# Convolution taps of tile 4 ahead of the first mean's product in a hybrid decoder trunk

## The edit

TensorE, at tile 6: the taps of tile 4 are issued ahead of the product of ones with `YA`, not behind it. VectorE: tile 4 is written to `Y` after the scaling of tile 7's gate and ahead of the scaling of tile 7's value, not at the end of tile 6. Each instruction is kept; only two places in the order change. `LN_FIRST` is 4, `LAG` is 2.

```diff
@@ TensorE
                 if m == 1:
                     pe.wait_ge(bias_landed, 32)
                     pe.matmul(PS[6][0:HEADS, 0:WINDOW], RELB[:], OHOT[:], start=True, stop=True).then_inc(bias_mm, 1)
+                if m >= LAG:
+                    conv_taps(m - LAG)
                 if m == LN_FIRST + LAG:
                     pe.wait_ge(first_sum, LN_FIRST - 1)
                     pe.wait_ge(rows_done, 1)
                     pe.matmul(PS[6][:, 0:W], ONES, YA[:], start=True, stop=True).then_inc(mean_mm, 1)
-                if m >= LAG:
-                    conv_taps(m - LAG)
@@ VectorE
                 scaled(m, 0, TG, CG, gate_right, gate_scaled)
+                if m == LN_FIRST + LAG + 1:
+                    conv_tile(LN_FIRST)
                 dve.wait_ge(tile_mm, 2 * m + 2)
...
                     lo_of_chunk(SPLIT_AT[m])
-                if m >= LAG:
+                if m >= LAG and m - LAG != LN_FIRST:
                     conv_tile(m - LAG)
```

## The computation

```python
def conformer_conv(x, ...):                     # layer 0; then a squared-ReLU MLP,
    h = rms_norm(x, norm_g)                     # layer 1 (attention), and another MLP
    a, gate = split(h @ w_in + b_in)
    u = a * sigmoid(gate)
    u = depthwise_causal_conv(u, dw, width=31) + dw_b
    u = silu(layer_norm(u, ln_g, ln_b))         # mean and variance over 1024 channels
    return u @ w_out + b_out
```

## Where the time went without the edit

| | |
|---|---|
| time, median of 3 runs | 355.66 us (355.2 to 356.83) |
| profiled execution | 355.63 us, span of its slowest core (core 1) 353.8 us |
| spans of the eight cores | 350.0 to 353.8 us |
| TensorE matmul busy, core 1 | 336.9 us, 95% of the span |
| VectorE / ScalarE / GpSimd busy | 187.3 / 149.8 / 82.4 us |
| chain that ended last | TensorE 73%, DMA 13%, VectorE 5%, issue 3%, ScalarE 3% |

### Its profile

How to read it: one execution, slowest core, us unless ns; L and a number is a source line. 1 busy time by engine, 2 the same in 40 slices (tenths; PEclk the granted TensorE clock), 3 DMA queues, 4 the chain that set the end, 5 groups by cost and what they waited for, 6 DMA issues and landing times.

```text
span 353.8 us, 6015 instructions; the slowest of 8 cores (350.0 to 353.8 us)
## 1 busy us (share of the span) xinstructions
PE 336.9 (95%) x2444; PEld 275.1 (78%) x2444; DVE 187.3 (53%) x298; ACT 149.8 (42%) x254; POOL 82.4 (23%) x92
## 2 busy tenths in 40 slices
PE   1999998898999999999999999999999999999995
PEld 1998887676999999999999999999949733333331
DVE  1574788233566899889887757566147500101000
ACT  2642433143645666666765363635046712211000
POOL 0143235634100586433446000101020000000000
PEclk9999999899999999999999999999999999999999
DMA  7969966756999999975996748384999999999992
GB/s 153 344 178 199 257 206 187 190 152 184 299 344 344 345 342 342 381 245 183 252 360 232 257 157 308 133 333 133 307 330 341 339 349 349 337 351 350 340 346 80
DMA packets 20091, 96.06 MB, mean 271 GB/s; under 512 B 2352, under 2 KB 8416, under 8 KB 9312
## 3 DMA queue, kind: packets, MB, share of 16 engines
q1 hardware_dynamic: 18256, 94.23, 80.6%
q10 hardware_dynamic: 1776, 1.42, 1.9%
q0 software_dynamic: 32, 0.02, 0.0%
HBM read 91.78 MB, written 0.29 MB: 260 GB/s over the span
## 4 chain that ended last, share of the span: by engine, by line
PE 73%; DMA 13%; DVE 5%; issue 3%; ACT 3%; SPq 1%; POOL 0%; ACTq 0%; DVEq 0%; POOLq 0%
PE bank L451 30%; PE bank L453 13%; DMA w_raw<-in_w_all 11%; PE bank L467 11%; PE bank L428 10%; PE bank L479 3%; DMA w_raw_in_hi<-in_w_all 2%; ACT w_hi L736 2%; DVE gate_scaled L993 1%; DVE w_lo L952 1%; PE bank L674 1%; SPq L363 1%; PE bank L651 1%; PE bank L680 1%; DVE rstd L983 0%
## 5 line engine op out<-in xcount | busy, mean ns | idle before, releaser
L952 DVE TENSOR_TENSOR w_lo<-w_raw,w_hi 128x1024 fp32r<-128x1024 f32 x74 | 92.2, 1274 | 29.6 <-ACT w_hi L736 29.5
L736 ACT ACTIVATE w_hi<-w_raw 128x2048 fp32r<-128x2048 f32 x37 | 70.7, 1910 | 21.0 <-PE bank L453 17.3
L451 PE MATMUL bank<-operand,w_hi 128*128 128x384 f32 x256 | 73.8, 362 | 0.0
L451 PE MATMUL bank<-hidden,w_hi 128*128 128x384 f32 x256 | 73.5, 360 | 0.0
L453 PE MATMUL bank<-hidden,w_lo 128*128 128x192 f32 x256 | 64.3, 251 | 0.0
L453 PE MATMUL bank<-operand,w_lo 128*128 128x192 f32 x256 | 63.9, 250 | 0.0
L453 PEld LDWEIGHTS bank<-hidden,w_lo 128*128 128x128 f32 x256 | 49.0, 191 | 0.0
L453 PEld LDWEIGHTS bank<-operand,w_lo 128*128 128x128 f32 x256 | 48.8, 191 | 0.0
L451 PEld LDWEIGHTS bank<-hidden,w_hi 128*128 128x128 f32 x256 | 48.1, 188 | 0.0
L451 PEld LDWEIGHTS bank<-operand,w_hi 128*128 128x128 f32 x256 | 48.0, 187 | 0.0
L1246 POOL TENSOR_TENSOR hidden<-relu_squared,hidden 128x192 fp32r<-128x192 f32 x32 | 32.7, 1032 | 59.4 <-ACT hidden L809 59.4
(11 more groups left out here) (197 smaller groups left out, 413.2 us busy)
## 6 DMA issues: line engine op xcount, KB each, us to landing
w_raw<-in_w_all SPq DMA_DIRECT2D x68, 1024.0 KB, 11.8
w_raw_in_lo<-in_w_all SPq DMA_DIRECT2D x7, 1024.0 KB, 17.7
w_raw_in_hi<-in_w_all SPq DMA_DIRECT2D x7, 1024.0 KB, 15.2
stack<-glu SPq DMA_DIRECT2D x30, 110.0 KB, 3.6
w_raw_in_residual<-in_w_all SPq DMA_DIRECT2D x2, 1024.0 KB, 22.9
w_raw_in_hi<-in_w_all SPq DMA_DIRECT2D x4, 256.0 KB, 7.1
residual<-in_x_t SPq DMA_DIRECT2D x4, 222.0 KB, 7.0
squares<-bias_scratch ACTq DMA_DIRECT2D x2, 384.0 KB, 8.5
```

The costliest lines, as they stand in the source:

```text
L451: pe.matmul(bank[:, 0:2 * width], wh[:, kk, js], operand.rearrange("p h t -> p (h t)"), start=start, stop=False)
L736: act.activation(hi_of(c)[:], raw(c)[:], ACT.Copy).then_inc(w_hi_done, 1)
L952: ins = dve.tensor_tensor(out=lo_of(c)[:, cols], in0=raw(c)[:, cols], in1=hi_of(c)[:, cols].bitcast(F32), op=ALU.subtract)
```

## On the chip

The edit hardly moved the run time (-0.38%).

| | before | changed |
|---|---|---|
| median of all executions | 356.53 us | 355.44 us |
| profiled execution | 355.63 us | 355.90 us |
| spans of the eight cores in it | 350.0 to 353.8 us, mean 352.2 | 349.6 to 354.1 us, mean 351.6 |

The ratio of the changed kernel to the kernel before is 0.9962, 95% interval 0.9946 to 0.9977 (disturbed executions, some 20 us longer, are left out of it): 0.38% faster, or 1.35 us of 355.66 us, which makes 354.3 us. The interval reaches past 0.5% on one side. The two profiled executions alone do not show the gain: each has one core that lost time, and the time is that core's.

What follows compares the result with a forecast made beforehand. TensorE was taken to bound this stretch. Core 1 would gain 2.4 us of wait plus about 1 us of taps, 3.4 us, but core 7 then ends last: 355.66 - 1.5, about 354.2 us, range 353.0 to 355.7.

Steps and rivals of the forecast that it cites:

- The gap and what fills it: TensorE after tile 6's product, core 1: tile 4's taps, ready, fill the 2.4 us wait; the sum is ready when they end.
- The clock: Tile 4's taps on core 1: about 1 us gained if the clock stays up; they took 3.89 us at 0.71.
- The shift reaches the end: From tile 7's product to the last weights: all hangs on TensorE releasing buffers, so core 1's 3.4 us should reach the end.
- Nothing given back: Before tile 7's gate: GpSimd's later subtractions (2.38 us) still end in time; VectorE's moved 0.42 us write falls where it waits anyway.
- the strongest way to the other side: Tile 7's gate: later mean delays subtractions and squares; output about 1 us later on cores hardly waiting, 356.7 us; slower 0.06.
- Which core ends last: At the kernel's end: core 7, waiting only 0.4 us, would end at 352.3 us and become the slowest.
- The sum of 1.5 us: Whole kernel: gain in the slowest core's span, core 1's 353.8 us before against core 7's 352.3 us after.

## Review

### Why the prediction was right, and where two of its steps missed

**The main cause.** Before the change TensorE stood still for 0.35 to 2.42 us (1.14 us in the mean of the eight cores) between tile 6's product and the mean's product, until GpSimd had finished the first sum. Tile 4's taps, 2.74 us of work that was ready, now fill that gap, and the wait is gone on seven cores and 0.18 us on the eighth. That the wait is the cause is shown from both sides. With TensorE's taps moved and VectorE's write left alone the kernel took 0.9959 of the time before, as with the whole change (0.9962); with the write moved alone, 1.0001. With neither moved, but the sum finished ahead of GpSimd's 1.9 us of diagonals, it took 0.9968, and no core waited. With the sum made some 1.2 us later it took 1.0059 in the old order and 0.9975 in the new one (on another chip, each against the kernel before there).

**The gap and what fills it: right.** The forecast was that stack, diagonals and bank are ready when tile 6's product ends, and that the sum is ready when the taps end. On core 1 the taps began right behind the product at 61.4 us, the sum ended at 63.44 us and was taken up at 64.14 us.

**The clock: right for core 1, and part of the gain.** The forecast gave core 1 about 1 us for taps that run at the full clock. They took 2.74 us against 3.89 us, with a granted clock of 1.00 against 0.71. The lower level of 1.2 GHz did not follow each wait: with VectorE's write moved alone, the clock stayed at 1.00 behind a wait of 2.15 us. It seems to matter to the slowest core above all. Over 29 executions the kernel before had 1.45 cores each with a mean clock under 0.9955, and in 16 of them the slowest core was such a one; the kernel with the taps moved alone had 0.56 over 9 executions on the same chip. The slowest core's span fell from 354.8 to 353.3 us (medians), the mean of all cores only from 352.1 to 351.5 us. So a gain in the slowest core of about 1.5 us stands on a mean gain of 0.6 us. How much of the difference is the clock's is not shown: no run holds the clock fixed.

**The shift reaches the end: right.** From the start of tile 7's taps to the end of the kernel the eight cores needed 273.8 us before and 273.9 us after. Weights stream at over 330 GB/s in the last quarter of the profile (but for its last slice), but the places they go to are given free by TensorE, so that stream moves with it.

**Nothing given back: missed.** The forecast had the later mean cost nothing, since the subtractions end ahead of tile 7's gate. They do, by 0.3 us, but behind them GpSimd builds tile 7's diagonals, and those now fall on VectorE's scaling of tile 7's gate. Timeline of core 5 before, GpSimd and VectorE: first tile 6's diagonals and scaled gate, then tile 7's.

```profile
60.03 1.91 POOL L1194 TENSOR_TENSOR diag<-tap_columns,consts 128x1024 f32<-128x1024 f32 x1 [3.83 <-DVE w_lo L952]
...
60.55 1.63 DVE L993 TENSOR_TENSOR gate_scaled<-gate_scaled,rstd 128x222 f32<-128x222 f32 x1
...
66.19 1.91 POOL L1194 TENSOR_TENSOR diag<-tap_columns,consts 128x1024 f32<-128x1024 f32 x1
...
69.65 0.39 DVE L993 TENSOR_TENSOR gate_scaled<-gate_scaled,rstd 128x222 f32<-128x222 f32 x1
```

And with the change, tile 7's: GpSimd, VectorE, and ScalarE behind it.

```profile
66.52 1.92 POOL L1196 TENSOR_TENSOR diag<-tap_columns,consts 128x1024 f32<-128x1024 f32 x1
...
66.88 0.39 DVE L992 TENSOR_TENSOR gate_scaled<-bank,gate_right_half 128x222 f32<-128x222 f32 x1 [4.41 <-ACT gate_right_half L764]
67.31 1.38 DVE L993 TENSOR_TENSOR gate_scaled<-gate_scaled,rstd 128x222 f32<-128x222 f32 x1
...
68.72 0.48 ACT L753 ACTIVATE gate<-gate_scaled,params 128x222 f32<-128x222 f32 x1 [0.96 <-DVE gate_scaled L993]
```

The same multiplication takes 1.38 us where it took 0.39, and ends at 68.69 us, 0.25 us behind the diagonals (68.44). Tile 6's, before the change, took 1.63 us and ended at 62.18 us, 0.24 us behind diagonals that ended at 61.94 us. It waits for GpSimd's instruction to end. On all eight cores and in both traces each such multiplication of tiles 5 and 6, and of tile 7 after the change, began beside the diagonals and ended 0.23 to 0.26 us behind them, 40 of 40, whether it took 0.52 or 1.64 us; tile 7's before the change began clear of them and took 0.39 us on all eight cores. The addition that the scaling begins with, one of whose two inputs is in a bank, took 0.39 us beside the same diagonals. The Trainium skill has this in "SBUF — State Buffer", section "SBUF: two separate sides": a VectorE instruction with two SBUF inputs and a GpSimd instruction that reads SBUF exclude each other for a whole instruction. The trace agrees, with the 0.23 to 0.26 us just named.

On core 5 the gate comes about 1 us later for it, VectorE's scaling of the value, for which ScalarE copies a half right behind the gate, 0.2 us later, and `glu` ends 0.3 us later: 2.62 us behind the end of the value's product instead of 2.29. The pause ahead of tile 7's taps grew by as much, 0.87 to 1.18 us. On core 7, which had only 0.35 us to win, the stretch from tile 6's product to those taps went from 16.20 to 16.11 us, so that nearly all was given back. That is the mechanism named as the strongest way to the other side, in kind (a later mean that holds up tile 7's gate), with a third of a microsecond instead of 1 us; ScalarE's four squares, which it named, were done in time.

**Which core ends last: missed.** The sum of 1.5 us took core 7, at 352.3 us, for the new slowest. Core 7 did span 352.3 us, but by chance: only 0.09 us of its 0.4 us came from this stretch, the rest from the parts ahead of it and behind it. And core 0 spanned 354.1 us: it paused 2.60 us for tile 7's stack, which came 6.3 us after its first issue where six cores had 5.0 to 5.3 us and core 2 had 5.5 us, and its clock was 0.84 from 80 to 88 us. Core 0, issues on SyncE's queue, before the change (a 1 MB weight chunk, then tile 7's stack) and with it:

```profile
65.71 0.59 SPq L395 DMA_DIRECT2D w_raw<-in_w_all  x1
72.03 1.20 SPq L363 DMA_DIRECT2D stack<-glu  x2
```

```profile
69.19 1.88 SPq L395 DMA_DIRECT2D w_raw<-in_w_all  x1
73.07 1.20 SPq L363 DMA_DIRECT2D stack<-glu  x2
```

TensorE's earlier arrival brings the two together: the stack was issued 6.3 to 8.1 us behind the chunk before the change, and 3.9 to 6.4 us behind it with the change, 3.9 us on core 0. With that chunk issued later no core paused over 1.18 us, and the kernel took 0.9948 of the time before, which its interval (0.9927 to 0.9969) does not separate from the change's 0.9962. The traces of the seven kernels in which the chunk stands ahead of the stack, eight cores each, bear the chunk out. On the 14 cores where the stack was issued 3.9 to 4.7 us behind it, the taps began 5.3 to 6.3 us behind that issue on nine and 4.9 to 5.1 us on five; on the 42 cores with more room, 4.9 us and up, never over 5.1 us. So a late stack goes with a chunk close ahead of it. Why only some of the close ones are late is open, and that it costs the kernel time is likely, not shown. The forecast size, 1.5 us, came near the measured 1.35 us partly by luck: the argument for it, the spans of one execution less their waits, does not hold for single cores, since waits and late stacks move from core to core between executions.

### What to carry to other kernels

Where an in-order engine waits for a small result, look for work behind it in its order that is ready, and put that in front; or make the producer finish the small result ahead of its larger job, which gave the same here. Price such a wait with the clock rows behind it, and over the cores, since the time is that of the slowest, which here was often one with a long wait (2.42 us, the longest of eight, before the change; 1.78 us, the second longest, with the write moved alone). Then look at what the engine's earlier arrival meets: here 0.3 us of GpSimd's work on the other side of a shared resource, and now and then a late transfer.

### What the runs showed of the hardware that was not expected

A TensorE wait of 2.24 to 3.16 us on all eight cores went with granted clocks of 0.50 to 0.65 from 64 to 68 us, and 64 small products took up to 5.4 us instead of 2.8. The idle time itself was about half of the damage on the slowest core: 3.16 us of wait, where the stretch from tile 6's product to tile 7's taps grew to 21.8 us, 5.6 us above the 16.2 us of the core that had waited 0.35 us in the kernel before, on another chip. VectorE's 128x222 multiplication of two SBUF tiles took 0.39 us alone and up to 1.64 us beside GpSimd's diagonals: it ended 0.23 to 0.26 us behind them in 40 of 40 cases, however long before their end it began.
